# Sparse heads of a hybrid attention layer multiplied by their values two at a time

## Chip, cores and metric

The kernel runs on all 8 cores of one Trainium2 chip. Each core computes 128 of the 1024 positions (rows of the output) and needs nothing from the others. The metric is the device time of the slowest core in microseconds (us).

## What is computed

One layer on x (1024 x 2048, fp32). Two groups of 8 heads of width 128 share one input projection and one output projection. Group A is chunked attention over a band of 640 keys with a learned bias. Group B is the sparse group: per query the best 256 keys of all 1024 are picked by a light indexer; all 8 heads share one key and one value head.

```python
proj = x @ w_in + b_in
qa, ka, va, ga, qb, kb, vb, gb, qi, ki, wi = split(proj)
ya = chunk_relpos_attention(qa, ka, va, rel_bias)             # group A: heads 0 to 7
yb = indexed_sparse_attention(qb, kb, vb, qi, ki, wi, 256)    # group B: heads 8 to 15, softmax(q k^T + mask) v
y = concatenate([ya * silu(ga), yb * silu(gb)]) @ w_out
ple = sigmoid(x @ w_pg + b_pg) * (p_i @ w_ple)
out = layer_norm(alpha * x + y + ple, ln_g, ln_b)
```

## The kernel before

Every fp32 operand is split in two parts that TensorE takes as `float32r`: `hi` (a cast by ScalarE) and `lo` (value minus `hi`, by VectorE, for part of the slabs by GpSimd). A product is three matmuls: hi by hi, lo by hi, hi by lo (`product3`, line 642).

**Slabs.** The weights come as 172 slabs of 128 x 1024 (512 KB). SyncE issues their transfers in order (`slab(n)`, line 552), each into the raw slot that an earlier slab has left. ScalarE casts a slab to `slab_hi` (`split_hi`, line 828), VectorE subtracts to `slab_lo` (`split_lo`, line 977), and TensorE multiplies it: six matmuls of 512 moving columns each (line 642). There are 4 slots of split slabs, so ScalarE can cast a slab when TensorE has done the one four before it. All slabs of the blocks K and V multiply by all keys' columns of x (384 and 256 columns per matmul); the other blocks by the core's own 128 columns.

**The late part.** `BLOCKS` (line 74) gives the order of the blocks; after V7 come QB1, GB1, PG1 to PG3 with PLE1 to PLE3, OA0 to OA3, OB0 to OB3: the 75 late slabs. In them x^T is dead but for the core's own columns, so its two halves `x_hi` and `x_lo` (80 KB a partition together, the tensor `x_home`) are filled anew at the places of `B_AT`: keys, values, y, queries of group B, and from 4 x 1024 on raw slabs, three in each half (`SPARE` = 6). With the 5 slots of `raw` these make a ring of 11.

**Heads of group B.** `make_schedule` (line 149) writes one order for all engines: the stages of the heads stand between the slabs. A head of group B starts every 45/7 slabs, and its stages lie at fixed distances in slabs (`B_STAGES`, `B_TURNS`):

```python
B_PERIOD = 45, 7
B_STAGES = {"scores": 0, "least": 1, "exp": 2, "norm": 3, "scale": 8, "pv": 10, "pv_sum": 11, "y_hi": 13, "y_lo": 14}
B_TURNS = 6, 8
```

Scores (TensorE), least (VectorE adds the mask and takes the minimum, line 1084), exp (ScalarE, line 919), two turns: TensorE transposes four tiles of 128 x 128 (line 731), ScalarE writes their hi part (line 834) and VectorE their lo part (line 983) into `prob_t`. Then `pv`: TensorE transposes the head's gate (line 805), and for each of the 8 key tiles multiplies the hi values by both parts of the turned probabilities (line 808, 256 moving columns) and the lo values by the hi part (line 809, 128 columns). ScalarE copies one half of the result to `pv_sum` (line 938), VectorE adds the other half (line 1103) and multiplies by the turned gate (line 1105), ScalarE casts the product (line 952), VectorE subtracts (line 1244), and the output projection OB takes the two parts. Group A's heads do the same with 5 key tiles.

All engines take their instructions strictly in this order. So before it casts the next slab ScalarE waits for `least` where an `exp` stands ahead, and TensorE waits for VectorE's `prob_t` where a `pv` stands ahead. In the prediction "even" heads are 8, 10, 12, 14 and "odd" heads 9, 11, 13, 15; a pair is an even head and the odd one after it, numbered 0 to 3.

## Time and profile before

| | |
|---|---|
| median of 3 runs | 595.0 us (594.81 to 595.55) |
| profiled execution, its own time | 594.8 us |
| its span, slowest core (5) | 593.0 us; the 8 cores span 581.0 to 593.0 us |
| TensorE matmuls busy | 559.4 us (94%) |
| weight loads busy | 511.2 us (86%) |
| VectorE busy | 420.5 us (71%) |
| ScalarE busy | 276.9 us (47%) |
| chain that ended last | 80% TensorE, 11% VectorE |

The profile is of one execution. Its time is 1.8 us above the span of the slowest core and 0.2 us under the median. TensorE's matmuls are pipelined: each row's duration reaches into the next one's, so a pace is read from starts, or from the chain. The late part of core 5 runs from 438 us to 581 us.

### The profile page before, as it was taken

The numbers are of one execution on the slowest core, as the hardware profiler recorded it, in microseconds if no ns is written. First come the engines' busy times: TensorE is split into PE (matmuls) and PEld (weight loads), VectorE is DVE, ScalarE is ACT, GpSimd is POOL, SyncE is SP. The second block draws the span as 40 slices with busy tenths as digits, with TensorE's granted clock in tenths as the row PEclk, the third lists the DMA queues.
The fourth block names the chain that finished last, engine by engine and source line by source line (L and its number), as shares of the span: only waits on it lengthen the run. The fifth ranks groups of instructions, "written<-read, shape, count | busy, mean of one in ns | idle before, by whom it ended". The sixth has DMA issues, their size and how long they took to land.

```text
span 593.0 us, 8513 instructions; the slowest of 8 cores (581.0 to 593.0 us)
## 1 busy us (share of the span) xinstructions
PE 559.4 (94%) x3292; PEld 511.2 (86%) x3292; DVE 420.5 (71%) x599; ACT 276.9 (47%) x393; POOL 164.7 (28%) x103
## 2 busy tenths in 40 slices
PE   5999899879899999999999999999989999999991
PEld 4999899667799998999989999989978788888881
DVE  3685662687443674875776876977459989999996
ACT  4555222656632234344244244153247677677770
POOL 2000711534631317318117127038302300100002
PEclk9999899989999999999999999999989999999997
DMA  7768663877522218429329328337149998999911
GB/s 198 217 180 253 216 206 102 259 238 224 164 73 72 81 40 254 159 72 272 110 75 297 118 80 271 103 125 247 63 140 309 312 360 275 265 329 324 311 72 71
DMA packets 32440, 111.74 MB, mean 188 GB/s; under 512 B 3872, under 2 KB 6064, under 8 KB 32016
## 3 DMA queue, kind: packets, MB, share of 16 engines
q1 hardware_dynamic: 30096, 102.32, 54.1%
q0 software_dynamic: 2304, 8.88, 5.2%
q8 instruction: 26, 0.43, 0.3%
q14 instruction: 14, 0.11, 0.1%
HBM read 110.13 MB, written 1.05 MB: 187 GB/s over the span
## 4 chain that ended last, share of the span: by engine, by line
PE 80%; DVE 11%; issue 3%; DMA 2%; ACT 2%; POOL 0%; SPq 0%; DVEq 0%; ACTq 0%
PE banks L642 72%; DVE slab_lo L977 5%; PE banks L731 3%; PE banks L808 3%; ACT slab_hi L828 1%; DMA raw<-in_w_slabs 1%; DMA raw<-in_x_t 1%; PE banks L809 1%; DVE prob_t L983 1%; DVE score L1150 1%; DVE row L1265 1%; PE banks L772 1%; DVE row L1253 1%; DVE stats L1051 0%; PE banks L773 0%
## 5 line engine op out<-in xcount | busy, mean ns | idle before, releaser
L603 POOL TENSOR_TENSOR slab_lo<-raw,slab_hi 128x1024 fp32r<-128x1024 f32 x53 | 130.0, 2463 | 260.6 <-ACT slab_hi L828 260.5
L828 ACT CAST slab_hi<-raw 128x1024 fp32r<-128x1024 f32 (+2 forms) x163 | 151.7, 944 | 88.2 <-PE banks L642 49.2
L977 DVE TENSOR_TENSOR slab_lo<-raw,slab_hi 128x1024 fp32r<-128x1024 f32 (+2 forms) x110 | 128.3, 1179 | 29.2 <-ACT slab_hi L828 18.5
L642 PE MATMUL banks<-slab_hi,x_hi 128*128 128x512 f32 (+2 forms) x352 | 137.7, 391 | 8.8 <-DVE slab_lo L977 4.9
L642 PE MATMUL banks<-slab_hi,x_lo 128*128 128x512 f32 (+2 forms) x352 | 133.1, 378 | 0.0
L642 PE MATMUL banks<-slab_lo,x_hi 128*128 128x512 f32 (+2 forms) x352 | 132.8, 377 | 0.0
L642 PE MATMUL banks<-x_hi,slab_hi 128*128 128x384 f32 (+1 forms) x512 | 121.4, 313 | 1.8 <-DVE masks_band L1011 1.8
L642 PE MATMUL banks<-x_lo,slab_hi 128*128 128x384 f32 (+1 forms) x512 | 119.9, 310 | 0.0
L642 PE MATMUL banks<-x_hi,slab_lo 128*128 128x384 f32 (+1 forms) x512 | 119.8, 310 | 0.0
L642 PEld LDWEIGHTS banks<-slab_hi,x_hi 128*128 128x128 f32 x352 | 67.3, 191 | 22.3 <-DVE slab_lo L977 6.9
L642 PEld LDWEIGHTS banks<-x_hi,slab_hi 128*128 128x128 f32 x512 | 80.4, 189 | 2.6 <-issue 2.0
L642 PEld LDWEIGHTS banks<-x_lo,slab_hi 128*128 128x128 f32 x512 | 79.8, 189 | 0.0
L642 PEld LDWEIGHTS banks<-x_hi,slab_lo 128*128 128x128 f32 x512 | 79.8, 189 | 0.0
L642 PEld LDWEIGHTS banks<-slab_hi,x_lo 128*128 128x128 f32 x352 | 67.5, 192 | 11.8
L642 PEld LDWEIGHTS banks<-slab_lo,x_hi 128*128 128x128 f32 x352 | 67.7, 192 | 9.3
L977 DVE TENSOR_TENSOR slab_lo<-x_home,slab_hi 128x1024 fp32r<-128x1024 f32 x40 | 48.3, 1218 | 5.8 <-ACT slab_hi L828 5.7
L834 ACT CAST prob_t<-banks 128x512 fp32r<-128x512 f32 (+1 forms) x34 | 17.4, 512 | 68.9 <-PE banks L731 68.9
L828 ACT CAST slab_hi<-x_home 128x1024 fp32r<-128x1024 f32 x40 | 41.7, 1052 | 10.8 <-PE banks L642 10.8
L983 DVE TENSOR_TENSOR prob_t<-banks,prob_t 128x512 fp32r<-128x512 f32 (+1 forms) x34 | 20.1, 591 | 29.7 <-ACT prob_t L834 29.6
L1162 DVE MAX8 best<-score 128x8 f32<-128x1024 f32 x32 | 39.2, 1224 | 2.2 <-DVE block_row L1056 0.6
L1157 DVE MATCH_REPLACE8 score<-best,score 128x1024 f32<-128x1024 f32 x32 | 38.7, 1208 | 0.0
L919 ACT ACTIVATE y_prob<-banks,low 128x640 f32<-128x640 f32 (+1 forms) x16 | 15.3, 958 | 34.0 <-DVE low L1084 34.0
(179 smaller groups left out, 583.5 us busy)
## 6 DMA issues: line engine op xcount, KB each, us to landing
raw<-in_w_slabs SPq DMA_DIRECT2D x132, 512.0 KB, 5.5
x_home<-in_w_slabs SPq DMA_DIRECT2D x40, 512.0 KB, 7.7
raw<-in_x_t SPq DMA_DIRECT2D x15, 512.0 KB, 4.8
bias_row<-in_b_rows POOLq DMA_DIRECT2D x13, 256.0 KB, 6.8
raw<-in_w_first SPq DMA_DIRECT2D x16, 164.0 KB, 3.8
row<-in_x_own POOLq DMA_DIRECT2D x1, 1024.0 KB, 10.4
toeplitz<-in_toep POOLq DMA_DIRECT2D x8, 128.0 KB, 4.1
kv_b<-in_ln_g POOLq DMA_DIRECT2D x1, 1024.0 KB, 12.7
```

The lines of the kernel that those rows point to most:

```text
L603: nc.gpsimd.tensor_tensor(l, raw_of(done)[:, at], f(h), ALU.subtract).then_inc(pool_lo_ok, 1)
L642: last = nc.tensor.matmul(o, ll if p == 2 else lh, rl if p == 1 else rh, start=first and p == 0 and opens, stop=final and p == 2 and closes)
L731: last = nc.tensor.transpose(o, t, i)
L772: nc.tensor.matmul(s_ps[:, at], qi[odd][:, t, :], ki_hi[:, at], start=True, stop=False)
L808: nc.tensor.matmul(two(pv_ps[:, 0:2 * P]), vh, pt[:, i, :, :], start=i == 0, stop=False)
L828: last = nc.scalar.copy(h, raw_of(n)[:, at])
L834: last = nc.scalar.copy(dst, src)
L919: nc.scalar.activation(prob_of(h)[:, 0:tiles_of(h) * P], s_ps[:, score_cols(h)], ACT.Exp, bias=low[:], scale=-1.0, accum_out=total[:]).the ...
L977: last = nc.vector.tensor_tensor(l, raw_of(n)[:, at], f(h), ALU.subtract)
L983: last = nc.vector.tensor_tensor(dst, src, f(h), ALU.subtract)
L1157: nc.vector.match_replace(out=score[:], in_to_replace=best[:], in_values=score[:], imm_value=TAKEN).then_inc(picked, 1)
L1162: nc.vector.max(best[:], score[:]).then_inc(picked, 1)
```

## The change

The `pv` stages of an even and the following odd head of group B become one, at the place of the odd head's. The turned probabilities of both heads lie side by side: for each key tile hi and lo of the even head, hi and lo of the odd one, 512 columns. The hi values are multiplied by all 512, the lo values by the two hi parts, 256 columns. So each value tile is loaded twice per pair, where it was loaded four times. The sum, the product with the gate and the split of y are done on 256 columns at once. The turned gates go to a bank of their own; the product of every pair goes to bank 7, where odd and even heads had one bank each.

The turned probabilities of group B now lie in `x_hi` (tiles 0 to 3) and `x_lo` (tiles 4 to 7), where the fifth and sixth raw slab were. These two raw slots move to where `prob_t` is, which group A needs until its last head; they join the ring only from the 19th late slab on. Until then it has 9 slots. The row of frequencies is kept in the row that later holds x.

```diff
+X_SLOTS = 4
 RAW_SLOT = [n % RAW for n in range(LATE_SLAB)]
 for _n in range(LATE_SLAB, N_SLABS):
-    _m = (_n - LATE_SLAB) % (RAW + SPARE)
+    _m = _n - LATE_SLAB
+    if _m >= RAW + X_SLOTS:
+        _m = (_m - RAW - X_SLOTS) % (RAW + SPARE)
     RAW_SLOT.append((LATE_SLAB + _m) % RAW if _m < RAW else _m)
...
-B_STAGES = {"scores": 0, "least": 1, "exp": 2, "norm": 3, "scale": 8, "pv": 10, "pv_sum": 11, "y_hi": 13, "y_lo": 14}
+B_STAGES = {"scores": 0, "least": 1, "exp": 2, "norm": 3, "scale": 8}
+
+PAIR_STAGES = {"pair_pv": 10, "pair_sum": 11, "pair_hi": 13, "pair_lo": 14}
...
-        stages += [(at + n - sooner * (what in ("y_hi", "y_lo")), (what, H_A + i)) for what, n in B_STAGES.items()]
+        stages += [(at + n, (what, H_A + i)) for what, n in B_STAGES.items()]
+        if i % 2:
+            stages += [(at + n - sooner * (n > 11), (what, i // 2)) for what, n in PAIR_STAGES.items()]
...
+    def pair_pt(r):
+
+        at = B_AT["slabs"] + X_SLOTS // 2 * SLAB
+        return (x_hi, x_lo)[r][:, at:at + 2 * SLAB].rearrange("p (t c q) -> p t c q", t=4, c=4)
+
+    def prob_t(h, r, part):
+
+        if h < H_A:
+            return pt[:, turned_tiles(h, r)[0]:turned_tiles(h, r)[-1] + 1, part, :]
+        return pair_pt(r)[:, :, 2 * (h % 2) + part, :]
...
             def slab(n):
-                if n >= LATE_SLAB + RAW + SPARE:
+                rounds = LATE_SLAB + 2 * (RAW + X_SLOTS)
+                if n >= rounds + SPARE - X_SLOTS:
                     wait_lo(sp, n - RAW - SPARE)
+                elif n >= rounds:
+                    sp.wait_ge(pv_ok, H_A)
+                elif n >= LATE_SLAB + RAW + X_SLOTS:
+                    wait_lo(sp, n - RAW - X_SLOTS)
                 elif n >= LATE_SLAB + RAW:
                     sp.wait_ge(proj_done, DONE_AT["V7"])
...
+                elif what == "pair_pv":
+                    p = step[1]
+                    h = H_A + 2 * p + 1
+                    pe.wait_ge(turn_read, turn_no("turn", h, 1) + 1)
+                    pe.wait_ge(b_lo, b_parts.index("v") + 1)
+                    pe.wait_ge(scaled, h + 1)
+                    pe.wait_ge(y_ok, H_A + p)
+                    if p == 0:
+                        pe.wait_ge(bank_read, EARLY_READ[PV_BANK_2])
+                    for i in range(2):
+                        nc.tensor.transpose(gate_ps[:, bass.ts(i, P)], gate_rows[:, bass.ts(2 * p + i, P)], ident[:])
+                    for i in range(KEY_TILES):
+                        vh, vl = value_parts(h, i)
+                        probs = pair_pt(i // 4)[:, i % 4]
+                        nc.tensor.matmul(pv_ps.rearrange("p (c q) -> p c q", c=4), vh, probs, start=i == 0, stop=False)
+                        last = nc.tensor.matmul(pair_ps[:, :, 0:P], vl, probs[:, 0:4:2, :], start=False, stop=i == KEY_TILES - 1)
                     last.then_inc(pv_ok, 1)
...
+            def pair_product(p):
+                dve.wait_ge(half_ok, H_A + p + 1)
+                ch.link(nc.vector.tensor_tensor(two(pv_sum[:]), pair_ps[:, :, 0:P], two(pv_sum[:]), ALU.add))
+                nc.vector.tensor_tensor(pv_sum[:], gate_ps, pv_sum[:], ALU.mult).then_inc(y_ok, 1)
```

The instructions of TensorE around the product of head 11, before (two matmuls of a slab ahead of it, then the gate's transpose and two of the 8 tiles):

```order
L642 MATMUL banks<-slab_lo,x_hi 128x512
L642 MATMUL banks<-slab_hi,x_lo 128x512
L805 MATMUL banks<-ident,gate_rows 128x128
L808 MATMUL banks<-prob_t,x_hi 128x256
L809 MATMUL banks<-prob_t,x_lo 128x128
L808 MATMUL banks<-prob_t,x_hi 128x256
L809 MATMUL banks<-prob_t,x_lo 128x128
```

and in the changed kernel, where the product of pair 1 stands at the same slab:

```order
L673 MATMUL banks<-slab_lo,x_hi 128x512
L673 MATMUL banks<-slab_hi,x_lo 128x512
L844 MATMUL banks<-ident,gate_rows 128x128 x2
L848 MATMUL banks<-x_hi 128x512
L849 MATMUL banks<-x_hi,x_lo 128x2x128
L848 MATMUL banks<-x_hi 128x512
L849 MATMUL banks<-x_hi,x_lo 128x2x128
```

Two gates are transposed, and each tile has 512 and 256 moving columns; at head 10's old place, between the two slabs there, TensorE has nothing but slabs.

VectorE around the even head 12, before (from the scaling of its gate to the first turned tiles of head 13):

```order
L1098 TENSOR_SCALAR gate_rows<-gate_rows,inv 128x128
L983 TENSOR_TENSOR prob_t<-banks,prob_t 128x4x128
L1084 ISA banks,low<-banks,score 128x1024
L1084 ISA low 128x1
L977 TENSOR_TENSOR slab_lo<-x_home,slab_hi 128x1024 x2
L1091 RECIPROCAL inv<-total 128x1
L977 TENSOR_TENSOR slab_lo<-x_home,slab_hi 128x1024
L1103 TENSOR_TENSOR pv_sum<-banks,pv_sum 128x128
L1105 TENSOR_TENSOR pv_sum<-banks,pv_sum 128x128
L977 TENSOR_TENSOR slab_lo<-x_home,slab_hi 128x1024 x2
L983 TENSOR_TENSOR prob_t<-banks,prob_t 128x4x128
```

and in the changed kernel from the same scaling on:

```order
L1144 TENSOR_SCALAR gate_rows<-gate_rows,inv 128x128
L1029 TENSOR_TENSOR x_lo<-banks,x_lo 128x4x128
L1130 ISA banks,low<-banks,score 128x1024
L1130 ISA low 128x1
L1023 TENSOR_TENSOR slab_lo<-x_home,slab_hi 128x1024 x2
L1137 RECIPROCAL inv<-total 128x1
L1023 TENSOR_TENSOR slab_lo<-x_home,slab_hi 128x1024
L1023 TENSOR_TENSOR slab_lo<-raw,slab_hi 128x1024 x2
L1029 TENSOR_TENSOR x_hi<-banks,x_hi 128x4x128
```

The lines 1103 and 1105 of the even head are gone, and so is its line 1244 further on; the split of y ahead of the scaling (not shown) is 256 wide and belongs to the pair before. All other steps keep their order; `x_lo` and `x_hi` stand where `prob_t` stood.

## Rows read from the trace of the kernel before

**Rows 1.** The page, part 4: the chain that ended last.

```profile
PE banks L642 72%; DVE slab_lo L977 5%; PE banks L731 3%; PE banks L808 3%; ACT slab_hi L828 1%; DMA raw<-in_w_slabs 1%; DMA raw<-in_x_t 1%; PE banks L809 1%; DVE prob_t L983 1%; DVE score L1150 1%; DVE row L1265 1%; PE banks L772 1%; DVE row L1253 1%; DVE stats L1051 0%; PE banks L773 0%
```

**Rows 2.** The chain in order of time: start us, us, what.

```profile
282.53 20.25 PE banks L642 x138
...
474.22 0.44 PE banks L731 x4
474.66 2.76 PE banks L642 x12
477.42 0.11 PE banks L805
477.53 0.12 PE banks L808
477.64 0.06 PE banks L809
...
557.37 5.57 PE banks L642 x24
```

**Rows 3.** VectorE's groups, 440 to 580 us: xcount | busy, mean ns | idle.

```profile
L983 DVE TENSOR_TENSOR prob_t<-banks,prob_t 128x512 fp32r<-128x512 f32 x16 | 10.9, 683 | 0.9 <-ACT prob_t L834 0.8
...
L1103 DVE TENSOR_TENSOR pv_sum<-banks,pv_sum 128x128 f32<-128x128 f32 x9 | 2.5, 283 | 0.0
```

**Rows 4.** The window from head 10's product to head 11's.

```profile
core 5: us, PE busy (x) PEld busy (x) DVE busy (x) ACT busy (x) POOL busy (x), PEclk, DMA share, GB/s
...
489.70:503.60 13.90, 13.90 (x74) 11.56 (x72) 13.13 (x20) 10.86 (x16) 0.54 (x1) 1.00 0.80 269
```

**Rows 5.** Timeline, pair 2: start us, us, row, [idle before].

```profile
513.17 0.60 PE L731 MATMUL banks<-ident,y_prob 128*128 128x128 f32 x4
...
518.97 1.23 DVE L977 TENSOR_TENSOR slab_lo<-x_home,slab_hi 128x1024 fp32r<-128x1024 f32 x1 [1.13 <-ACT slab_hi L828]
...
521.06 0.39 PE L642 MATMUL banks<-slab_hi,x_hi 128*128 128x512 f32 x1
```

**Rows 6.** Timeline, pair 1: VectorE, and head 11's product.

```profile
493.39 1.23 DVE L977 TENSOR_TENSOR slab_lo<-x_home,slab_hi 128x1024 fp32r<-128x1024 f32 x1 [0.17 <-ACT slab_hi L828]
...
503.07 0.68 DVE L983 TENSOR_TENSOR prob_t<-banks,prob_t 128x512 fp32r<-128x512 f32 x1
...
503.80 0.33 PE L805 MATMUL banks<-ident,gate_rows 128*128 128x128 f32 x1
```

**Rows 7.** Timeline, pair 0: head 8's product and what follows.

```profile
464.15 1.21 DVE L977 TENSOR_TENSOR slab_lo<-raw,slab_hi 128x1024 fp32r<-128x1024 f32 x1
...
464.28 0.33 PE L805 MATMUL banks<-ident,gate_rows 128*128 128x128 f32 x1 [0.91 <-DVE prob_t L983]
...
467.70 0.40 PE L642 MATMUL banks<-slab_hi,x_hi 128*128 128x512 f32 x1
...
469.04 1.23 DVE L977 TENSOR_TENSOR slab_lo<-x_home,slab_hi 128x1024 fp32r<-128x1024 f32 x1 [0.82 <-ACT slab_hi L828]
...
476.27 0.68 DVE L983 TENSOR_TENSOR prob_t<-banks,prob_t 128x512 fp32r<-128x512 f32 x1
...
477.26 0.27 PE L805 MATMUL banks<-ident,gate_rows 128*128 128x128 f32 x1
```

**Rows 8.** Timeline, pair 3: head 15's turned tiles and product.

```profile
554.51 0.68 DVE L983 TENSOR_TENSOR prob_t<-banks,prob_t 128x512 fp32r<-128x512 f32 x1
...
555.24 0.33 PE L805 MATMUL banks<-ident,gate_rows 128*128 128x128 f32 x1
```

**Rows 9.** TensorE's wait at the late part's start, and the window there.

```profile
438.22 0.47 PE L642 MATMUL banks<-slab_hi,x_hi 128*128 128x512 f32 x1 [2.09 <-DVE y_prob L1216]
...
436.00:446.00 10.00, 7.91 (x32) 6.30 (x31) 6.99 (x9) 5.68 (x8) 0.00 (x0) 0.83 0.74 238
```

**Rows 10.** DMA issues (xcount, KB, us to landing): page, and 436 to 470 us.

```profile
raw<-in_w_slabs SPq DMA_DIRECT2D x132, 512.0 KB, 5.5
...
x_home<-in_w_slabs SPq DMA_DIRECT2D x13, 512.0 KB, 11.5
```

97 lines of the change are left out of this document (50 added, 47 removed).

## Prediction

> **What bounds the kernel now.** First the page's chain [rows 1]: TensorE's slab matmuls hold 72% of the span, and its products for the sparse heads 4%. Then the chain in order of time [rows 2], for what TensorE's work costs on the path. Four turns take 0.44 us, 0.11 each. Twelve slab matmuls of 512 columns take 2.76 us, 0.230 each. In a sparse head's product the gate's transpose takes 0.11 us and each key tile 0.12 to 0.17 + 0.06 = 0.231 us. The product has 8 tiles, so a head costs TensorE 0.11 + 8 x 0.231 = 1.96 us. A tile has 256 + 128 = 384 moving columns, which at 2.4 GHz is 0.160 us: the pace is not set by columns, and 0.115 per matmul is what a weight load leaves. In the key and value blocks 138 matmuls, 384 and 256 columns in turn, take 20.25 us, 0.2935 a pair; their 640 columns are 0.267 us, so there columns set the pace, with 0.027 on top.
>
> The window between two products [rows 4] says what a page cannot: TensorE is busy all 13.90 us, but VectorE is too for 13.13. In this stretch the two run nose to tail. So the question is not what TensorE saves, but how far it can run ahead of VectorE.
>
> **The change, part by part.**
>
> *TensorE's work.* A pair's tile moves 512 + 256 = 768 columns: 0.320 us, plus the 0.027 of the key blocks, 0.347 us. Bounds: 0.320 (columns alone) and 0.462 (two of today's tiles, nothing saved); I take 0.347, since the rows nearest in shape are the key blocks'. A pair costs 2 x 0.11 + 8 x 0.347 = 3.00 us where two heads cost 3.92: 0.92 less per pair, 3.7 us in all, if nothing else bound. The Trainium skill ("TensorE: Matmul & The Clock Gate", Back-to-back issue gap) has columns / 2.4 GHz + 2.5 ns per matmul: by it a tile is 0.325 us, a pair 2.82, and the time 0.7 us less than the sum below. The slab matmuls of [rows 2] need 0.230 us where it says 0.216, so I stay with the rows.
>
> But the work moves too. At the even head's place TensorE loses 1.96 us; at the odd head's place it is given 3.00 - 1.96 = 1.04 us more. The second is paid in full, since TensorE is on the path there. The first is earned only as far as VectorE and ScalarE have the next operand ready. Now pair by pair; every slack is the time between the end of what VectorE made and TensorE's use of it.
>
> *Pair 2* [rows 5]. TensorE turns the even head's second half at 513.17. Behind that stand, in fixed order: the hi and lo parts of the turned tiles, VectorE's least for head 13, ScalarE's exp for it, and only then ScalarE's cast of a later slab. VectorE waits 1.13 us for that cast, ends the slab at 518.97 + 1.23 = 520.20, and TensorE takes it at 521.06: slack 0.86. The chain begins with TensorE's own turn, so it doesn't move when the even product (at 516.4, between turn and slab) goes. Of 1.96 us it lets 0.86 through; the pair's split of y ahead of it is 256 wide and takes 0.13 more. Earned: 0.7 us. Then TensorE stands still for 1.2 us.
>
> *Pair 1* [rows 6]. After a short wait at 493.39 VectorE works without a gap until it has head 11's turned tiles at 503.07 + 0.68 = 503.75; head 11's product starts 0.05 later, already waiting. Out of this stretch go the even head's sum, product and split of y: 3 x 0.283 us [rows 3], of which 0.65 shortens it, since neighbouring rows overlap by some 0.07. Earned: 0.65 us.
>
> *Pair 3* [rows 8]. The same: tiles ready at 554.51 + 0.68 = 555.19, product at 555.24; VectorE's stretch gets shorter by about the same 0.65. Earned: 0.7 us.
>
> *Pair 0* [rows 7]. Head 8's product waits 0.91 us for its turned tiles. Without it that wait goes too, 2.9 us in all. The second slab behind it is ready at 464.15 + 1.21 = 465.36 and used at 467.70: 2.3 us come through. Further on VectorE gives up the 0.82 us that it waits for a slot of TensorE's, some 0.3 in shorter waits of that kind, and 0.65 of the even head's operations: head 9's turned tiles (now 476.27 + 0.68 = 476.95) come 1.8 us sooner, and its product, now at 477.26, had 0.3 to spare. Earned: 2.1 us.
>
> *VectorE's wider operations.* 128 columns cost 0.283 us, 512 cost 0.683 [rows 3]; 256 lie between, 0.42 by a straight line, bounds 0.283 and 0.566. Per pair three of them instead of six save 0.44 us. Counted above where it lies on the path; elsewhere VectorE waits for slots and it is worth nothing. ScalarE's two copies likewise.
>
> *The raw ring.* For the first 18 late slabs it has 9 slots, not 11. The second slab of the old surplus waits for nothing new (its slot was left long ago), and the next ones are issued up to 5 us later. The transfers of that time take 11.5 us to land where 5.5 is the usual [rows 10]: over 6 us of it is queueing, so a later issue shortens the queue and not the supply. Cost 0; were the queue to run dry, up to 2 us.
>
> *Unchanged or covered.* The gate's second transpose is in the 3.00. The product of a pair waits for VectorE's product of the pair before: 26 us earlier, so nothing. Writing turned tiles with a wider stride: the same operations of 512, nothing. After the last product TensorE runs alone for 5.57 us, then the end hands on whatever it gained [rows 2]; the last pair's y may be 0.4 us late for the fourth slab of OB0, covered by VectorE, which paces the tail.
>
> **The sum.** Earned 2.1 + 0.65 + 0.7 + 0.7 = 4.15 us; paid 4 x 1.04 = 4.16. Nothing is left. The profiled execution took 594.8 us, 0.2 under the median of the runs, so I forecast 594.8 us. With a measurement's resolution of 0.2%, 1.2 us, that is no change. The pair's tile can be off by 0.01 to 0.02 us (32 of them: 0.6 us at most), the slacks by 0.15 each (0.6 in all): the forecast's own range is 593.6 to 596.0.
>
> **Rivals.**
>
> *TensorE alone decides (590.0 us).* If the slacks are elastic, because VectorE and ScalarE also follow TensorE through the slots they wait for, everything is earned: 3.7 us, head 8's wait of 0.9 and head 11's of 0.2, so 594.8 - 4.8. For it: TensorE is busy 94% and holds 80% of the chain. Against: in [rows 4] VectorE could give only 0.77 us in 13.9, and the chain of pair 2 hangs on a turn and not on a slot. The Trainium skill ("Perfetto Trace Analysis", Identifying the Most-Contended Engine) would have the busiest engine worked on first, and by its measures that is TensorE here too, with weight loads at 86%. Half elastic gives 592.4.
>
> *The clock falls (slower, 596.5 to 599.9 us).* After TensorE had stood 2.09 us its granted clock was 0.83 over the next 10 us [rows 9]: 1.7 us lost. After head 8's 0.91 us it stayed at full. I forecast new stands of 1.2 us or so in each of pairs 1 to 3. Between 0.91 and 2.09 it decides; if one is long enough, 596.5, if all three, 599.9. It needs the stands to be nearly twice mine.
>
> *The ring runs dry (slower, 596.8 us).* The 2 us above. It would show as ScalarE waiting for a transfer between 453 and 470 us.
>
> *The pair is no cheaper than two heads.* Tiles of 0.46 us: 4 x 0.92 = 3.7 us more, 598.5. Nothing in the rows has 512 columns taking more than 0.23.
>
> **How the numbers follow.** The forecast 0.58; TensorE alone, whole 0.14 and half 0.13; clock 0.08; ring 0.03; a dear pair 0.04. Of the forecast's case 0.03 lies at the low end, over 0.2% under 595.0. Faster by over 0.2%: 0.14 + 0.13 + 0.03 = 0.30. Slower: 0.08 + 0.03 + 0.04 = 0.15. Same: 0.55. The range takes in the half elastic case with 1 us of its own and one fall of the clock: 591.4 to 596.8. Left out are the whole elastic case, the dear pair and the worst of the clock, 0.2 together.
>
> **What would show it.** Right: a pair's product takes 3.0 us from its first transpose to the next slab; around the even heads' old places TensorE waits 0.6 to 1.3 us for `slab_lo` or turned tiles, so its matmul time falls by 3.7 us and its idle time grows by as much; VectorE is busy over 93% between products. Wrong: no such waits and a span shorter by over 3 us; a tile of the pair far from 0.347 us; a granted clock under 1 between 466 and 560 us; ScalarE waiting for transfers of slabs.

## The result, and the profile after

| | before | changed |
|---|---|---|
| median, runs side by side | 595.0 us (594.72 to 596.53, 5 runs) | 599.65 us (597.36 to 603.13, 5 runs) |
| ratio to before, 95% interval | | 1.0075 (1.0049 to 1.0100) |
| second time, another chip | 594.24 us (12 runs) | 597.8 us, ratio 1.0050 (1.0028 to 1.0072) |
| profiled execution | 594.8 us, span 593.0 | 598.38 us, span 596.5 (core 7) |
| TensorE matmuls busy | 559.4 us | 556.0 us |

The medians are over all executions, the ratios over the fast ones alone, since in some executions of any of these kernels the cores of one die show a lower granted clock and take longer.

The change makes the kernel slower by 0.5 to 0.75%, 3.0 to 4.6 us. The forecast was 594.8, with 591.4 to 596.8 as its range: wrong.

The page of the changed kernel: busy time, and the chain that ended last.

```profile
PE 556.0 (93%) x3228; PEld 502.8 (84%) x3228; DVE 413.4 (69%) x587; ACT 276.1 (46%) x385; POOL 165.1 (28%) x103
...
PE 68%; DVE 15%; DMA 8%; issue 3%; ACT 3%; POOL 2%; SPq 0%; DVEq 0%; ACTq 0%
PE banks L673 62%; DMA raw<-in_w_slabs 5%; DVE slab_lo L1023 5%; PE banks L762 3%; DMA raw<-in_x_t 3%; ACT slab_hi L868 2%; POOL slab_lo L634 2%; PE banks L848 1%; DVE x_lo L1023 1%; PE banks L831 1%; DVE score L1199 1%; PE banks L849 1%; DVE row L1314 1%; DVE row L1302 1%; DVE banks L1130 0%
```

TensorE has less to do, as forecast, and the kernel takes longer: TensorE's share of the chain went from 80% to 68%, VectorE's from 11% to 15%. The 3.4 us between 559.4 and 556.0 are no clean measure of the saving: they compare core 5, the busiest of the 8 before, with core 7. Over the whole span the mean core is busy 555.8 us before and 554.8 after; from the 13th late slab to the end it is 118.3 and 116.1. The chain's shares differ by core too: slab transfers hold 5% of core 7's chain and 2 to 3% of the other seven.

What TensorE waits for from 455 us on, core 7 of the changed kernel: us in total, times, longest.

```profile
PE banks L673 <- DVE slab_lo L1023: 2.4, 4, 0.7
PE banks L673 <- DVE block_row L1102: 1.7, 1, 1.7
PE banks L844 <- DVE x_lo L1029: 1.4, 2, 1.1
PE banks L673 <- DVE x_lo L1293: 0.6, 1, 0.6
```

The same view of before, core 5, has one line:

```profile
PE banks L805 <- DVE prob_t L983: 0.9, 1, 0.9
```

So 0.9 us of standing became 6.1 on these two cores. Where they stand is read from the start of each slab's first matmul. The 75 late slabs are numbered 1 to 75; the products of pairs 0 to 3 stand between the 19th, 32nd, 45th and 58th slab and the next. Each number is a mean over the 8 cores, in us, with the slab of the product counted in the product:

| stretch | before | changed | forecast of the difference |
|---|---|---|---|
| slabs 1 to 12 | 22.8 | 23.0 | 0 |
| slabs 13 to 18 (head 8's product is in these) | 14.32 | 12.25 | -2.1 |
| slab 19, product of head 9 / pair 0 | 3.28 | 5.87 (4.55 to 7.02 by core) | +1.04 |
| slabs 20 to 31 | 23.05 | 22.97 | -0.65 |
| slab 32, product of head 11 / pair 1 | 3.56 | 4.39 | +1.04 |
| slabs 33 to 44 | 23.05 | 22.56 | -0.7 |
| slab 45, product of pair 2 | 3.29 | 4.39 | +1.04 |
| slabs 46 to 57 | 21.74 | 20.58 | -0.7 |
| slab 58, product of pair 3 | 3.36 | 4.89 | +1.04 |
| slabs 59 to 74 | 22.32 | 22.71 | 0 |
| slab 75 to the end | 13.55 | 13.58 | 0 |
| slab 13 to the end | 131.5 | 134.2 | 0 |
| late part | 154.3 | 157.2 | 0 |

From slab 19 on all stretches but pair 0's and the last are the same on every core to 0.1 us; the last differs by up to 0.4 us. (Slabs 1 to 12 take 22.0 us on some cores and 23.6 on the others of either kernel, without and with the loss of clock of [rows 9]. Sums are therefore taken from slab 13.) Three places are not as forecast: pair 0's product, pair 1's 12 slabs, and the last pair's product with the tail.

**Pair 0: a load that nobody waited for.** The chain in order of time, core 7: start us, us, what.

```profile
473.22 0.45 PE banks L762 x4
...
473.71 0.06 DVE block_row L1102
...
474.31 1.22 DVE banks L1130
...
475.59 1.08 DVE slab_lo L1023
476.67 0.20 DVE gate_rows L1144
476.87 0.61 DVE x_lo L1029
...
477.52 0.44 PE banks L844 x2
```

TensorE's product (L844) waits for turned tiles, these for `least` (L1130), and this for GB1's evacuation (L1102), which begins as TensorE ends a turn (L762). That it waits for the turn is an inference of the view, and wrong. On core 5, where the wait is longest, the timeline names another releaser:

```profile
465.40 1.21 DVE L1023 TENSOR_TENSOR slab_lo<-x_home,slab_hi 128x1024 fp32r<-128x1024 f32 x1
469.31 0.69 DVE L1102 TENSOR_TENSOR block_row<-banks,bias_row 128x512 f32<-128x512 f32 x1 [2.70 <-DMA bias_row<-in_b_rows]
```

The instruction that issues this load, core 7 and then core 5 (first start, and the time to landing):

```profile
L601 POOL DMA_DIRECT2D bias_row<-in_b_rows x1: 577/577/577, 465.3 to 465.3; - x1
...
DMA to landing us min/median/max: 8.3/8.3/8.3
...
L601 POOL DMA_DIRECT2D bias_row<-in_b_rows x1: 577/577/577, 459.6 to 459.6; - x1
...
DMA to landing us min/median/max: 9.6/9.6/9.6
```

465.3 + 8.3 = 473.6 and 459.6 + 9.6 = 469.2: both evacuations start as their load lands, and so it is on all 8 cores (0.08 us behind the landing on each; the load takes 7.1 to 9.6 us). Now the kernel before, core 5, the core of the rows ahead of the prediction:

```profile
L571 POOL DMA_DIRECT2D bias_row<-in_b_rows x1: 577/577/577, 464.2 to 464.2; - x1
...
DMA to landing us min/median/max: 8.7/8.7/8.7
```

```profile
471.83 1.23 DVE L977 TENSOR_TENSOR slab_lo<-x_home,slab_hi 128x1024 fp32r<-128x1024 f32 x1 [0.15 <-ACT slab_hi L828]
472.99 0.69 DVE L1056 TENSOR_TENSOR block_row<-banks,bias_row 128x512 f32<-128x512 f32 x1
```

The load landed at 472.9 and was used at 472.99. There was no idle time to see, and no more than 0.1 us of cover. On the other cores of that execution it landed 0.2 to 1.5 us ahead of its use, but for one where VectorE already waited 0.2 us for it. The forecast had VectorE there 1.8 us sooner, and no core had that much cover.

**Pair 1: a bank.** VectorE around the evacuation of PG1, and TensorE's first matmul of PG2, core 7:

```profile
489.90 1.22 DVE L1130 CUSTOM_DVE_ANT_0 banks<-banks,score 128x1024 f32<-128x1024 f32 x1
...
491.04 1.22 DVE L1023 TENSOR_TENSOR slab_lo<-x_home,slab_hi 128x1024 fp32r<-128x1024 f32 x1
492.17 0.68 DVE L1102 TENSOR_TENSOR block_row<-banks,bias_row 128x512 f32<-128x512 f32 x1
```

```profile
493.00 0.47 PE L673 MATMUL banks<-slab_hi,x_hi 128*128 128x512 f32 x1 [1.68 <-DVE block_row L1102]
```

In the late part the blocks take two banks in turn, so PG2 takes PG1's, with only PLE1's one slab between them, and VectorE evacuates PG1 behind head 11's `least` and a slab. The product of head 10 stood at this place and covered it.

**Pairs 2 and 3.** The chain of [rows 5] again, core 7: `least`, then ScalarE's exp, its cast, VectorE's slab, and TensorE.

```profile
517.82 1.23 DVE L1130 CUSTOM_DVE_ANT_0 banks<-banks,score 128x1024 f32<-128x1024 f32 x1
...
521.31 1.23 DVE L1023 TENSOR_TENSOR slab_lo<-x_home,slab_hi 128x1024 fp32r<-128x1024 f32 x1 [1.13 <-ACT slab_hi L868]
```

```profile
519.14 1.12 ACT L959 ACTIVATE y_prob<-banks,low 128x1024 f32<-128x1024 f32 x1 [1.63 <-DVE low L1130]
...
520.25 1.98 ACT L868 CAST slab_hi<-x_home 128x1024 fp32r<-128x1024 f32 x2
```

```profile
522.60 0.50 PE L673 MATMUL banks<-slab_hi,x_hi 128*128 128x512 f32 x1 [0.69 <-DVE slab_lo L1023]
```

This is the stand that was forecast, on the chain that it named. With the slab ahead of it, which is late too, the two slabs take 1.4 us more than their pace.

**The tail.** OB0's fourth slab waits for the last pair's y, and what it waits is not won back:

```profile
566.52 0.47 PE L673 MATMUL banks<-slab_hi,x_hi 128*128 128x512 f32 x1 [0.55 <-DVE x_lo L1293]
```

### The profile page after: what moved, and what is told of

It is laid out like the page before. It is cut to its first block, busy times and chain, and to the rows that moved or that the text cites. A ratio compares the mean times of both kernels' runs of the same rounds, so it can differ in the third digit from the quotient of the medians.

```text
span 596.5 us, 8353 instructions; the slowest of 8 cores (587.8 to 596.5 us)
## 1 busy us (share of the span) xinstructions
PE 556.0 (93%) x3228; PEld 502.8 (84%) x3228; DVE 413.4 (69%) x587; ACT 276.1 (46%) x385; POOL 165.1 (28%) x103
## 3 DMA queue, kind: packets, MB, share of 16 engines
HBM read 110.13 MB, written 1.05 MB: 186 GB/s over the span
## 4 chain that ended last, share of the span: by engine, by line
PE 68%; DVE 15%; DMA 8%; issue 3%; ACT 3%; POOL 2%; SPq 0%; DVEq 0%; ACTq 0%
PE banks L673 62%; DMA raw<-in_w_slabs 5%; DVE slab_lo L1023 5%; PE banks L762 3%; DMA raw<-in_x_t 3%; ACT slab_hi L868 2%; POOL slab_lo L634 2%; PE banks L848 1%; DVE x_lo L1023 1%; PE banks L831 1%; DVE score L1199 1%; PE banks L849 1%; DVE row L1314 1%; DVE row L1302 1%; DVE banks L1130 0%
## 5 line engine op out<-in xcount | busy, mean ns | idle before, releaser
L1023 DVE TENSOR_TENSOR slab_lo<-raw,slab_hi 128x1024 fp32r<-128x1024 f32 (+2 forms) x110 | 126.9, 1165 | 36.3 <-ACT slab_hi L868 22.2
L874 ACT CAST prob_t<-banks 128x512 fp32r<-128x512 f32 (+1 forms) x18 | 8.0, 445 | 56.1 <-PE banks L762 56.1
L1029 DVE TENSOR_TENSOR prob_t<-banks,prob_t 128x512 fp32r<-128x512 f32 (+1 forms) x18 | 9.2, 509 | 28.1 <-ACT prob_t L874 28.1
```

Of the source, the lines that this page charges most:

```text
L874: last = nc.scalar.copy(dst, src)
L1023: last = nc.vector.tensor_tensor(l, raw_of(n)[:, at], f(h), ALU.subtract)
L1029: last = nc.vector.tensor_tensor(dst, src, f(h), ALU.subtract)
```

## Experiments

All times are medians and ratios to the kernel before, timed beside it on the same chip. The chips differ (the kernel before took 597.3 beside ring_only, two_products and the two with early_bias in their names, 594.2 beside after_again, evac_first and the two with pool_share, 599.2 beside the two with share_, and 593.6 beside the others), so across them only ratios are compared. "From slab 13" is the mean over the 8 cores of one profiled execution, from the 13th late slab to the end: 131.5 us before, 134.2 for the changed kernel.

### Is it the kernel, and is it the late part?

**after_again**: the changed kernel, no edit.

> The changed kernel once more, on the chip of the three runs beside it. If what was measured is the kernel and not the chip, it is slower than before by 0.5 to 1.0% again, and the late part of the trace shows the same stretches: 4.6 to 7.0 us for pair 0's product by core, 22.9 to 23.0 for the 12 slabs behind it, 4.4 for the products of pairs 1 and 2 and 4.9 for pair 3's. Rival: under 0.3%, and the first result had a chip's share in it.

597.8 us, ratio 1.0050 (1.0028 to 1.0072). From slab 13: 134.2; pair 0's product 4.36 to 8.73 us by core, the stretches behind it within 0.02 of the first trace, the last one within 0.06. It is the kernel. The 8.73 us of core 6 are a stand of 2.56 and something more:

```profile
473.24 0.44 PE L844 MATMUL banks<-ident,gate_rows 128*128 128x128 f32 x2 [2.56 <-DVE x_lo L1029]
```

```profile
466.00:472.00 6.00, 4.68 (x23) 3.54 (x21) 3.13 (x5) 2.29 (x3) 0.54 (x1) 1.00 0.97 268
472.00:478.00 6.00, 4.76 (x19) 4.08 (x20) 4.83 (x7) 3.91 (x6) 0.00 (x0) 0.72 1.01 370
```

Behind the stand the granted clock is 0.72 over 6 us: at 1.2 GHz in place of 2.4 for 3.4 us, so 1.7 us of work lost. This is the clock's rival, on one of the 16 cores of the two traces, at pair 0.

The first part, to the first late slab, took 433.2 us on the mean core before, 435.8 in the first trace of the changed kernel and 433.8 in this one: the 2.6 us that seemed lost there are scatter.

**ring_only**: before, with the new memory and ring, and separate products.

```diff
-    _m = (_n - LATE_SLAB) % (RAW + SPARE)
+    _m = _n - LATE_SLAB
+    if _m >= RAW + X_SLOTS:
+        _m = (_m - RAW - X_SLOTS) % (RAW + SPARE)
...
+                        probs = pt[:, i, :, :] if h < H_A else pair_pt(i // 4)[:, i % 4, 2 * (h % 2):2 * (h % 2) + 2, :]
```

> The kernel before with the change's memory alone: the ring of 9 raw slots that later grows to 11, the row of frequencies kept in the row that later holds x, group B's turned probabilities in x_hi and x_lo by parity of the head. Every head keeps its own product. Theory A (all that was lost was lost between 438 us and the end, by the pairing): 595.0 us, within 0.7; the late part takes 154.3 us as before. Theory B (the memory layout costs the first part 2.4 us, by the row of frequencies or the later loads): 597.4 us, with the loss ahead of the first late slab. Theory C (the smaller ring costs in the late part): ScalarE waits for a slab's transfer between 445 and 470 us, and the late part is over 155.5.

596.1 us, ratio 0.9989 (0.9969 to 1.0010); from slab 13, 131.2. The late part takes 155.2 us, 0.9 over before, and all of that is in slabs 1 to 12, for which two cores of a die with a lower clock (0.965 to 0.970 over the span) took 25.4 us and the other six 23.6. In its chain TensorE holds 84% and the DMA 4%. The layout, the smaller ring and the moved row of frequencies cost nothing that the time shows: theory A.

**two_products**: the changed kernel with narrow matmuls at the odd place.

```diff
-                        nc.tensor.matmul(pv_ps.rearrange("p (c q) -> p c q", c=4), vh, probs, start=i == 0, stop=False)
+                    for a in range(2):
+                        for i in range(KEY_TILES):
...
+                            nc.tensor.matmul(two(pair_ps[:, a, :]), vh, probs, start=i == 0, stop=False)
```

> The changed kernel, but at the odd head's place the two heads are multiplied one after the other, with 256 and 128 moving columns, into the same bank. Theory A (the wide matmuls are worth what the prediction's sum says, and at the odd place TensorE is on the path): a product takes 3.92 us in place of 3.00, 4 x 0.92 = 3.7 us over the changed kernel's 599.65, so 603.3 us. Rival (what was lost at the waits gives it back): TensorE has stands after the odd products as well, and less than half of it, 1.8 us, shows: 601.5 or less.

601.97 us, ratio 1.0090 (1.0059 to 1.0121). In the trace the products of pairs 1, 2 and 3 take 5.24, 5.25 and 5.73 us for 4.39, 4.39 and 4.89, and from slab 13 it is 137.6 for 134.2: 0.85 us per pair, 3.4 in all. By the trace this is theory A: the wide matmul is worth nearly what the forecast said, and it is paid on the path. In the slowest core's time only 0.9 to 2.4 us of it shows (0.15 to 0.4%, against the two ratios of the changed kernel), within intervals of 0.3%; by that number alone the rival would not be ruled out. The mean of the 8 cores' spans over the timed executions sides with the trace: 5.6 us over the kernel before, where the changed kernel has 1.7 (after_again, another chip).

### Pair 0: the load of GB1's bias row

**early_bias**: GpSimd issues the load ahead of its rotation of QB1's row.

```diff
                     pool.wait_ge(bank_read, DONE_AT[step[1]])
+                    if step[1] == "QB1":
+                        bias_load("GB1")
```

> The changed kernel with one load moved: GpSimd issues GB1's bias row ahead of its rotation of QB1's row, not behind it. Theory A (pair 0's product stands because VectorE, ahead of the turned tiles' lo part, waits in GB1's evacuation for this row): the stretch from the last slab before pair 0's product to the next slab falls from 4.6 to 7.0 us (by core) to 4.4 on all cores, and the time falls by 1 to 1.9 us, to 597.8 to 598.7. Rival (the load only stands in for another wait, the operations of VectorE themselves being late): the product still starts over 1 us late and the time falls by under 0.5 us.

598.11 us, ratio 1.0030 (1.0011 to 1.0049). The product takes 4.36 to 4.42 us on all cores, as by theory A; but slabs 13 to 18 take 12.6 for 12.2, and from slab 13 it is 133.3, only 0.9 less.

**before_early_bias**: the same edit in the kernel before.

> The kernel before with the same load moved. Theory A (before, head 8's product kept the chain so late that the row had always landed): no change, 595.0 us within 0.7, head 8's product still waits about 0.9 us. Rival (moving GpSimd's load is worth something by itself, through the DMA queues): 594 or less.

597.17 us, ratio 1.0009 (0.9991 to 1.0028): no change in time, but slabs 13 to 18 take 15.4 us on the mean core for 14.3, and 16.4 to 18.5 on four cores (from slab 13: 133.1). On core 0 head 8's product stands 2.1 us, for 1.3 before, and the granted clock is 0.83 from 456 to 466 us. Why it stands longer, the timelines say. VectorE's split of y, and GpSimd beside it, core 0:

```profile
452.88 2.60 DVE L1235 TENSOR_TENSOR x_lo<-y_prob,x_hi 128x1024 fp32r<-128x1024 f32 x1
```

```profile
452.94 0.75 POOL L515 TENSOR_TENSOR block_row<-block_row,own_tab 128x256 f32<-128x256 f32 x1
453.65 0.74 POOL L516 TENSOR_TENSOR block_row<-block_row,own_tab 128x256 f32<-128x256 f32 x1
```

Before, core 5, the same subtraction and the rotation's first operation:

```profile
457.07 1.76 DVE L1233 TENSOR_TENSOR x_lo<-y_prob,x_hi 128x1024 fp32r<-128x1024 f32 x1
```

```profile
456.11 1.65 POOL L515 TENSOR_TENSOR block_row<-block_row,own_tab 128x256 f32<-128x256 f32 x1 [35.80 <-DVE block_row L1056]
457.71 1.73 POOL L516 TENSOR_TENSOR block_row<-block_row,own_tab 128x256 f32<-128x256 f32 x1
```

A subtraction of this size between tensors in SBUF takes 1.22 us by itself, an operation of the rotation 0.74. Beside each other one of them waits for the other's end. On core 0 the subtraction began with the rotation and took 2.60 us, some two of its operations more; before, on core 5, it came in the middle of one and took 1.76, and the rotation's first operation, which had come in the middle of a slab's subtraction, took 1.65. The load's 0.54 us of issue moved the rotation so that two of its operations went first, and VectorE paid. The Trainium skill ("SBUF — State Buffer", SBUF: two separate sides) has it that a VectorE operation with two inputs in SBUF and a GpSimd operation that reads SBUF exclude each other for a whole instruction; the rows agree.

**bias_apart**: the load gets a place of its own and goes ahead of all that.

```diff
+    g_bias = vb[:, 0:COL]
...
+                if b == "QB1" and s == (6, 0):
+                    pool.wait_ge(b_lo, b_parts.index("v") + 1)
+                    wait_bias(pool, "QB1")
+                    pool.dma_start(g_bias, io["b_rows"][BIASED.index("GB1")].partition_broadcast(P)).then_inc(bias_in, 16)
```

> The changed kernel, but GB1's bias row has a place of its own (where the values of group B were, dead by then), and GpSimd loads it ahead of the whole rotation of QB1's row, at QB1's seventh slab. Unlike early_bias the rotation starts when it did. Theory A (pair 0 stands for the landing of that load and for nothing else): the product of pair 0 takes 4.4 us to the next slab on all cores, where the changed kernel's took 4.4 to 8.7, the 6 slabs ahead of it 12.3 as before the edit, the late part 155.4 us on the mean core where it was 156.8 to 157.2; the slowest core gains 1.5 to 2.5 us on the changed kernel. Rival (what early_bias showed: the stretch ahead of the product grows by what the product gives): the late part stays over 156.5.

594.26 us, ratio 1.0013 (0.9994 to 1.0032). Product 4.36 to 4.43 us on all cores, slabs 13 to 18 12.2, late part 155.7, from slab 13 132.9. Theory A. The load costs 1.3 us from slab 13 on the mean core. In the time it is 0.4 to 0.6% (ratio to ratio), 2.2 to 3.7 us, where each ratio has an interval of 0.2% to either side. The wait with its clock is 0 to 4.3 us by core, and the slowest core counts, so more than the mean is to be expected; that it is more here is likely and not shown. Without the late load the kernel takes as long as the one before within the interval.

### Pairs 1 to 3: which wait is it?

**evac_first**: VectorE evacuates PG1 ahead of the slab, not behind it.

```diff
-                while done < lead(step):
+                while done < lead(step) and step != ("mm", "PG1", 7, 0):
```

> The changed kernel, but VectorE evacuates PG1's bank ahead of the subtraction of the slab of that moment, not behind it. Theory A (pair 1 earned nothing because PG2's first matmul waits 1.68 us for the bank of PG1): the wait falls by 1.13 us, one slab's subtraction, to 0.55, the 12 slabs between the products of pairs 0 and 1 take 21.9 us in place of 22.95, and the time falls by 1.0 us. Rival (VectorE's whole queue binds, the bank only shows it): the wait comes back at a slab_lo within the next few slabs, the stretch takes over 22.6 us, and the time falls by under 0.4.

597.44 us, ratio 1.0059 (1.0044 to 1.0075). Slabs 20 to 31 take 21.92 us, as theory A has it, and then pair 1's product 5.10 for 4.39. TensorE's waits on core 3:

```profile
488.95 0.47 PE L673 MATMUL banks<-slab_hi,x_hi 128*128 128x512 f32 x1 [0.56 <-DVE block_row L1102]
501.62 0.44 PE L844 MATMUL banks<-ident,gate_rows 128*128 128x128 f32 x2 [0.45 <-DVE x_lo L1029]
```

1.1 us gained at the bank, 0.7 given back at the turned tiles: 0.3 left, by the trace, and nothing in the time. Theory A is right for the stretch; for the time the rival's end came, by another place than it named.

**later_softmax**: `least`, exp and norm one slab later.

```diff
-B_STAGES = {"scores": 0, "least": 1, "exp": 2, "norm": 3, "scale": 8}
+B_STAGES = {"scores": 0, "least": 2, "exp": 3, "norm": 4, "scale": 8}
```

> The changed kernel with least, exp and norm of each sparse head one slab later, so that the slab of that moment is cast and subtracted ahead of them. Theory A (in pairs 2 and 3 ScalarE's exp, which waits for VectorE's least, holds up the casts of slabs that TensorE then stands for; in pair 1 the same least holds up the evacuation of PG1's bank): the stands of 0.43 and 1.0 ahead of pair 2's product and of 0.8 and 0.5 around pair 3's go, the one for the bank falls from 1.68 to 0.8: the 12 slabs between products take 22.1, 21.1 and 19.7 us in place of 22.95, 22.55 and 20.6, the late part is 2 to 3 us shorter. Rival (VectorE's sum of work binds, in whatever order it is done): the stands move to other slabs or to the products, and the late part is under 1 us shorter.

594.95 us, ratio 1.0019 (1.0000 to 1.0038). Slabs 20 to 31: 22.19 (theory A: 22.1). Slabs 33 to 44: 22.48 (not 21.1). Slabs 46 to 57: 20.24 (not 19.7), pair 3's product 4.98. Slabs 13 to 18 take 13.6 for 12.2 (a stand of 1.9 us for a slab, 0.7 in the changed kernel), and behind them pair 0's product 4.84 for 5.87, for the load has mostly landed by then. From slab 13: 133.5. Theory A holds for the bank and fails for pairs 2 and 3; the rival's prediction, that stands move, is what the trace shows.

**before_later_softmax**: the same in the kernel before.

> The kernel before with the same three stages one slab later. Theory A: TensorE hardly stood there, so no change, within 0.5 us (some 0.2 at head 11's product and 0.3 between can go). Rival: the later exp makes the turns late, a stand of up to 1 us per head.

598.9 us, ratio 1.0070 (1.0034 to 1.0105). Slabs 33 to 44 take 24.4 us for 23.05: TensorE now waits 1.1 us for PG2's bank at PG3's first slab. Head 15's product takes 3.76 for 3.36, its turned tiles being late; the other products take no longer. From slab 13: 133.2. Slower, as the rival had it, but more by a bank than by the turns that it named.

**apart_later**: both edits.

> The changed kernel with both edits, the bias row's own place and the later softmax. Theory A (the two losses are apart from each other): the late part falls by the sum of the two, to 152.5 to 153.5 us, which is under the 154.3 of the kernel before, and the time is 0.1 to 0.3% under before. Rival (one queue behind both, VectorE's): the late part ends at 155 us, no faster than before.

595.0 us, ratio 1.0014 (0.9995 to 1.0033); from slab 13, 132.9, just as bias_apart. The rival: the two don't add.

### Is it VectorE's sum?

**half_lo**: bias_apart, and VectorE subtracts half of each slab (the other half of the lo part is left out) for 45 slabs.

```diff
+                    if LATE_SLAB + 13 <= n < LATE_SLAB + 58:
+                        at, h, l = slice(0, SLAB // 2), h[:, 0:SLAB // 2], l[:, 0:SLAB // 2]
```

> bias_apart, with VectorE subtracting only the first 512 of the 1024 columns for 45 slabs between pair 0 and pair 3 (the lo part of the other columns is left as it was in the slot). That leaves out 45 x 0.54 = 24 us of VectorE's work and none of TensorE's. Theory A (VectorE's sum of work is why the even heads' time does not come through): TensorE's stands go, the 12 slabs between products take 21.3, 21.1 and 19.8 us in place of 22.95, 22.57 and 20.57, the products 4.35, and the late part is 4 us shorter, at 151.5 to 152. Rival (a chain through turn, cast, least and exp, of which VectorE is one link only): half of that or less, 153.5 or more.

**before_half_lo**: the same in the kernel before.

> The kernel before with the same 45 half subtractions (the same part left out). TensorE stood there only 0.9 us for head 8 and 0.2 for head 11: the late part is 1 to 1.5 us shorter than 154.3, at 153. By Theory A half_lo is then faster than this one by 1 to 1.5 us: the pair pays once VectorE is out of the way. Rival: this one gains as much as half_lo and more, and the pair does not pay at all.

**half_hi**: bias_apart with half of ScalarE's casts left out instead.

> bias_apart, with ScalarE casting only the first 512 of the 1024 columns for the same 45 slabs (the hi part of the others is left as it was). That leaves out 45 x 0.5 = 22 us of ScalarE's work. Theory A (VectorE's sum binds, ScalarE only follows): under 1 us off the late part, since VectorE then starts a slab 0.5 us sooner only where it waits for the cast. Rival (ScalarE's chain binds): 2 us or more off it.

| | time, ratio (interval) | slabs 20-31 | 33-44 | 46-57 | product of pair 3 | from slab 13 |
|---|---|---|---|---|---|---|
| bias_apart | 594.26, 1.0013 (0.9994 to 1.0032) | 22.97 | 22.56 | 20.57 | 4.90 | 132.9 |
| half_lo | 592.18, 0.9965 (0.9945 to 0.9984) | 22.45 | 21.51 | 20.04 | 4.39 | 129.3 |
| half_hi | 594.13, 1.0019 (0.9994 to 1.0044) | 22.96 | 21.78 | 20.16 | 4.90 | 131.5 |
| before | 593.63 | 23.05 | 23.05 | 21.74 | 3.36 (head 15) | 131.5 |
| before_half_lo | 592.9, 0.9987 (0.9969 to 1.0005) | 23.05 | 23.10 | 21.74 | 3.29 | 130.5 |

half_lo takes 3.6 us off bias_apart (theory A said 4; 0.3 of it is in the last stretch, which the edit doesn't touch), and only 1.0 off before. With VectorE out of the way the paired kernel is 1.2 us shorter than the unpaired one from slab 13 on, and by the mean of the 8 cores' spans over its timed executions too (586.2 against 587.4). By the slowest core's time the two can't be told apart: their intervals overlap. Theory A, with two marks against its numbers: slabs 20 to 31 came down to 22.45 and not 21.3, since the wait for PG1's bank only fell from 1.7 to 1.2; and half_hi, which was to give under 1 us, gave 1.4 (1.2 of it in slabs 33 to 57): in pairs 2 and 3 ScalarE's cast behind exp is a link of the same chain. So VectorE's work is the larger part of what holds the even heads' time back, and not all of it. What is left in half_lo, core 2:

```profile
PE banks L678 <- DVE block_row L1109: 1.2, 1, 1.2
PE banks L678 <- DVE slab_lo L1030: 0.6, 2, 0.4
PE banks L678 <- DVE x_lo L1300: 0.6, 1, 0.6
```

### Can VectorE be relieved with all of the work done?

**pool_share**: the changed kernel, GpSimd takes every sixth slab's lo part.

```diff
     if n >= LATE_SLAB:
-        return False
+        return n < N_SLABS - 20 and (n - LATE_SLAB) % 6 == 5 and n > LATE_SLAB + 12
```

> The changed kernel, with the lo part of seven of the late slabs (every sixth, from the 18th late slab to the 54th) made by GpSimd in place of VectorE, which gives VectorE back 7 x 1.14 = 8 us between 465 and 560 us. Theory A (VectorE's queue is what TensorE stands for in pairs 2 and 3): the stands of 0.43 and 1.0 us ahead of pair 2's product and of 0.8 and 0.5 us around pair 3's go, 2.5 us less than the changed kernel, with the bank's wait in pair 1 perhaps 0.5 shorter. Rival 1 (ScalarE's chain behind exp binds and not VectorE): the stands stay, under 0.5 us. Rival 2 (GpSimd's subtraction of 2.4 to 2.7 us is late for its own slab or slows VectorE beside it): the same or slower than the changed kernel.

600.95 us, ratio 1.0116 (1.0097 to 1.0135). TensorE's longest wait, core 3:

```profile
PE banks L673 <- POOL slab_lo L634: 1.8, 1, 1.8
```

One of the seven, the 54th late slab, comes 1.8 us late on every core, and behind it the granted clock is 0.91 for 18 us on seven of the eight; slabs 46 to 57 take 23.3 us there, 21.8 on core 6, whose clock stayed whole, and 20.6 in the changed kernel. From slab 13 it is 137.0. Rival 2.

**before_pool_share**: the same in the kernel before.

> The kernel before with the same seven slabs given to GpSimd. Theory A (before, TensorE was on the path nearly everywhere in this stretch and VectorE only just in time): it has 0.2 to 0.8 us of waits to lose, so 594.3 to 595.0. Rival (VectorE paces the stretch before as well): over 1.5 us less.

596.73 us, ratio 1.0047 (1.0030 to 1.0063): slower, which neither expectation had (the cause is under apart_pool). From slab 13: 132.9 for 131.5; head 9's, 13's and 15's products take 0.2 to 0.4 more each, slabs 46 to 57 0.3.

**apart_pool**: bias_apart with four chosen slabs.

```diff
-        return False
+        return n - LATE_SLAB - 5 in (21, 25, 33, 46)
```

> bias_apart, with the lo part of four slabs made by GpSimd, all computed in full: the slabs that stand 21st, 25th, 33rd and 46th behind QB1's sixth, each with 2.2 to 3 us between its lo part and its use, where GpSimd takes 1.3 us longer. Theory A: the wait for PG1's bank falls from 1.68 to 0.6, that of 1.43 ahead of pair 2's product to 0.4, that around pair 3 by 0.6: the late part is 2.5 us shorter than bias_apart's 155.7, at 153.2, and the time is 0.1 to 0.3% under before. Rival 1 (GpSimd's part comes late for its slab, as in pool_share): a stand at one of the four slabs, no gain. Rival 2 (the chain turn to exp binds in pair 2 whatever VectorE does): only pair 1 gains, 0.7 to 1 us.

595.97 us, ratio 1.0045 (1.0013 to 1.0076). Slabs 20 to 31 fell to 21.93, by the whole 1.0 of the bank, but pair 1's product rose to 5.45 for 4.40 and slabs 33 to 44 to 23.01 for 22.56. From slab 13: 133.1. No case that was expected: nothing at the four slabs themselves, and still a loss behind them. The trace shows where the price was paid: in other operations of VectorE that read SBUF alone. Two of its groups, 480 to 550 us, core 2; in bias_apart they have a mean of 691 and 280 ns:

```profile
L1234 DVE SCALAR_TENSOR_TENSOR row<-row,block_row 128x512 f32<-128x512 f32 x3 | 5.3, 1758 | 0.1
L1149 DVE TENSOR_SCALAR gate_rows<-gate_rows,inv 128x128 f32<-128x128 f32 x6 | 3.8, 633 | 0.0
```

The first of the three, which takes 0.69 us in bias_apart, and GpSimd's subtraction beside it:

```profile
489.32 2.69 POOL L635 TENSOR_TENSOR slab_lo<-x_home,slab_hi 128x1024 fp32r<-128x1024 f32 x1 [4.12 <-ACT slab_hi L873]
490.37 2.19 DVE L1234 SCALAR_TENSOR_TENSOR row<-row,block_row 128x512 f32<-128x512 f32 x1
```

VectorE's operation ends 0.55 us behind GpSimd's. Two of the four slabs meet such an operation, and a third meets a scaling of the gate: 2.42 us where it takes 0.28. From slab 13 to 58 VectorE is busy 88.2 us on the mean core, in bias_apart 88.0, though it has four slabs of 1.22 us less to do: it wasn't relieved at all. In before_pool_share it is the same: an operation L1180 of 0.69 us took 1.72 and 2.12 and two of VectorE's own slabs 2.47 and 2.58 (core 0), and of the 8.5 us of seven slabs VectorE was relieved of 2.8.

**share_256** and **share_384**: bias_apart, and of each of 45 slabs GpSimd takes the last 256 (384) columns. The cut shows VectorE's side.

```diff
+                    if shared(n):
+                        at, h, l = slice(0, SHARE), h[:, 0:SHARE], l[:, 0:SHARE]
                     last = nc.vector.tensor_tensor(l, raw_of(n)[:, at], f(h), ALU.subtract)
```

> bias_apart, with 256 of the 1024 columns of each of the 45 slabs between pair 0 and pair 3 subtracted by GpSimd and 768 by VectorE, all of it computed. VectorE is relieved of 45 x 0.27 = 12 us, half of what half_lo left out; GpSimd needs 0.6 to 0.7 us for its slice, less than VectorE's 0.96, so no slab comes later. Theory A (only VectorE's sum counts): half of half_lo's gain, 1.8 us, late part 153.9 and time at that of before or 0.1% under it. Rival (GpSimd's operations hold VectorE up, as its rotation did with one of 1.77 to 2.6 us in place of 1.23): VectorE's slices take over 1.1 us and nothing is gained.

> The same with 384 columns for GpSimd and 640 for VectorE: relieved of 45 x 0.41 = 18 us, GpSimd's slice 0.9 to 1.0 us. Theory A: three quarters of half_lo's gain, 2.7 us, late part 153.0, time 0.1 to 0.3% under before. Rival: GpSimd's slice becomes the later one of the two (over 1.2 us) and the stands stay: late part 155 or more.

602.99 us, ratio 1.0065 (1.0030 to 1.0101), and 605.23 us, ratio 1.0099 (1.0071 to 1.0127); from slab 13, 134.5 and 135.9. Groups by shape in share_256, 480 to 550 us, core 2: xcount | busy, mean ns.

```profile
L1041 DVE TENSOR_TENSOR slab_lo<-x_home,slab_hi 128x768 fp32r<-128x768 f32 x18 | 20.6, 1147 | 3.0 <-ACT slab_hi L884 2.9
L646 POOL TENSOR_TENSOR slab_lo<-raw,slab_hi 128x256 fp32r<-128x256 f32 x16 | 20.3, 1281 | 11.8 <-ACT slab_hi L884 11.8
L646 POOL TENSOR_TENSOR slab_lo<-x_home,slab_hi 128x256 fp32r<-128x256 f32 x18 | 18.8, 1052 | 19.2 <-ACT slab_hi L884 19.1
L1041 DVE TENSOR_TENSOR slab_lo<-raw,slab_hi 128x768 fp32r<-128x768 f32 x15 | 17.5, 1181 | 3.8 <-ACT slab_hi L884 3.7
```

The 768 columns cost VectorE 1.15 to 1.18 us on the mean, where alone they take 0.94 to 0.96 (both are in the timeline) and 1024 take 1.22: three quarters of the work for 95% of the time. GpSimd's 256 columns take 1.05 to 1.28 and alone 0.72. The rival, and a loss besides: TensorE stands 2.2 us for GpSimd's slices on this core, 3.4 on core 7. The Trainium skill ("Perfetto Trace Analysis", Optimizing Scalar/DVE Operations) warns that handing work from VectorE to GpSimd might not help, as the two share a read port of SBUF; the rows agree.

## Why the forecast was wrong

Three steps failed: that head 9's turned tiles come 1.8 us sooner (pair 0), that 0.65 us come through in pair 1, and that VectorE covers the last pair's y. By the forecast's own steps:

- **A pair's product, 3.00 us.** From the first transpose at 477.52 to the next slab at 480.62 it took 3.10; against a single head's, 3.29 to 4.39, it is +1.10 where 1.04 was forecast. Right, 0.06 short per pair, 0.24 in all. two_products shows the saving at the odd place directly, 0.85 us per pair for the forecast's 0.92.
- **Pair 0 earned 2.1.** Slabs 13 to 18 gave 2.07. But the step went on to say that head 9's turned tiles would come 1.8 us sooner, and this failed: ahead of them in VectorE's queue stands GB1's evacuation, held by a load that lands 7 to 10 us after its issue. 1.5 us on the mean core, 0 to 4.3 by core, once with a fall of the clock in it. The step followed what VectorE does and what it waited for before; it did not ask what each of its instructions would wait for if it came sooner. bias_apart shows the cause.
- **Pair 1 earned 0.65.** It earned 0.08. The forecast looked only at the stretch behind head 10's old place. The place itself covered the wait for PG1's bank, 1.68 us. evac_first and later_softmax show that this wait alone is not the price either: 1.1 us off it gave 0.3.
- **Pair 2 earned 0.7, then a stand of 1.2 us.** 0.5, and the stand 1.4. **Pair 3, 0.7:** 1.2 in its 12 slabs, less 0.5 at its own product, where the turned tiles were late: 0.7. The sizes are right, and pair 2's chain is the one that was named. But VectorE's queue was not full: from 483 to 545 us it was busy 56.1 of 62.0 us (core 7; before, core 5, 56.9), 90% where the forecast named over 93% as a sign of being right. half_hi shows the other link, ScalarE's casts.
- **The last pair's y, 0.4 us late, "covered by VectorE".** The lateness was right and the cover was not: slabs 59 to 74 took 0.39 us more.
- **VectorE's wide operations 0.42 us:** 0.42. **The ring costs 0:** so ring_only. **The clock:** the forecast saw its danger in pairs 1 to 3, where no stand passed 1.68 us and the clock stayed whole. It did fall at pair 0, on one core of after_again, behind the stand that no step had foreseen.

- **The sum.** The misses of the mean core: pair 0's wait 1.5, pair 1 0.6, pair 2 0.2, the tail 0.4, the products' tiles 0.2, less what head 11's product waited before (0.2): 2.7 us, which is the 131.5 to 134.2 from slab 13. The slowest core lost 3.0 to 4.6. That the metric takes the slowest of 8 cores, and that a wait which differs by core weighs more there, was not in the forecast either; how much of the rest this explains stays open. In the profiled execution the slowest core, 7, was so by its first part (439.0 us, the mean 435.8) and not by its load (133.9 us from slab 13, the mean 134.2).
- **The rivals.** None of them was it. TensorE did not decide alone: even with half of VectorE's slab work left out in 45 slabs it still stood 2.4 us. The chance of 0.15 for slower went to the clock, the ring and the tile's price, none to what the change uncovers at the places that it empties.

What stays open is whether half_lo's gain can be had with all of the work. The versions that handed work to GpSimd don't answer it, since they hardly relieved VectorE; a GpSimd slab that meets none of VectorE's operations on SBUF was not tried. Of other orders of the heads' stages one was tried (apart_later), and no version with all of the work beat the kernel before.

## What to carry to other kernels

Work that is taken from between two steps was also the cover of what ended beneath it. Ask at that very place for everything that would be late if the engine came there sooner: banks, landings, the follower's queue, above all loads that land just before use, for an instruction without idle time may have 0.1 us of cover. When several engines run nose to tail, a saving on the busiest comes through only if the followers are relieved as well; leaving half of a follower's work out, with the same done to the kernel before, tells in two runs what it would be worth. Before counting work as handed over, look at the follower's busy time: in apart_pool VectorE's didn't fall. And a wait that depends on a landing differs by core, so where the slowest core counts it can cost more than its mean.
